# Narrow level products, spread norm operations and a new order of loads in a transformer block with forgetting attention and HGRN2

## What was changed

1. Levels 0 and 1 multiply only the 64 keys that have a partner (the lower ones of each group), out to 64 partitions; level 1's keys are packed into a new tile `key_low`, and the result is copied into `A` by plain copies instead of a predicated one.
2. Half 0's norm operations are spread over the down steps 3 to 8 of product 6, one tile a step, as are the evictions of product 5 and of product 3 that remained.
3. After the last step one weight split and two adds of squares stand ahead of the four last evictions; the second split follows the third eviction. In the mixer's half 1 the units 0 and 1 go through the tiles together; half 1's `norm_sum` and `norm_turn` come at other places in units 1 and 2.
4. In both feed-forwards, pairs 6 to 10 of the down product's loads are issued between the other loads.
5. q's squares come ahead of the forget gate's on ScalarE; triples of the attention's fill are moved to later steps.

```diff
+        NORM_AT = {3: 0, 4: 1, 5: 2, 6: 3, 7: 4, 8: 5}
+        EVICT_LOW = [{3: (0,), 4: (1,), 5: (2,), 6: (3,)}.get(t, ()) for t in range(DT)]
+        EVICT_HIGH = [{7: (0,), 8: (1,), 9: (2,), 10: (3,)}.get(t, ()) for t in range(DT)]
...
 def seven_loads(f):
                 load_E(f, 0)
-                for g in range(4):
-                    load_B22(f, g)
-                load_E(f, 1)
-                for t in range(6, DT):
+                def load_next_pair(t):
                     taken_by_dve(f, 1, t - 6)
                     load_pair(f, t)
+                load_B22(f, 0)
+                load_B22(f, 1)
+                load_next_pair(6)
+                load_next_pair(7)
+                load_B22(f, 2)
+                load_B22(f, 3)
+                load_next_pair(8)
+                load_E(f, 1)
+                load_next_pair(9)
+                load_next_pair(10)
...
 def attention(i, pending):     # TensorE
-                per_step = (8, 1, 2, 2, 2, 3, 3, 3, 3, 4, 3, 4, 3, 2, 2, 2, 2, 4) if pending else \
+                per_step = (8, 1, 2, 2, 1, 3, 3, 2, 4, 4, 3, 4, 3, 2, 2, 2, 3, 4) if pending else \
...
 def level(i, l):
+                rows_ = P // 2 if l < 2 else P
                 for t in range(TT):
-                    last = pe.matmul(ps[:, 2, l % 2, t * 64:(t + 1) * 64], dec[:, (l + 1) % 2, t * P:(t + 1) * P],
+                    keys = key_low[:, t * rows_:(t + 1) * rows_] if l == 1 else dec[:, (l + 1) % 2, t * P:t * P + rows_]
+                    last = pe.matmul(ps[0:rows_, 2, l % 2, t * 64:(t + 1) * 64], keys,
                                      q_up[:, t * 64:(t + 1) * 64], start=True, stop=True)
...
 def mixer_pe():
+                        if hf == 1 and n == 1:
+                            continue
                         for k in range(KD):
                             if n == 0:
                                 pe.wait_ge(norms[1].h, KD * hf + k + 1)
-                            if (hf, n, k) == (1, 2, 4):
+                            if (hf, n, k) == (0, 1, 3):
+                                norm_sum(norms[1], 1, 6)
+                            if (hf, n, k) == (0, 2, 1):
+                                norm_turn(norms[1], 1, 6)
+                            if (hf, n, k) == (1, 2, 6):
                                 pe.wait_ge(a_sq, 1)
                                 token_sums(qk_rms, stage)
-                            last = three_pass(ps[:, n, hf], w_hi[slot][:, k], w_lo[slot][:, k],
-                                              h_hi[:, k, token_half[hf]], h_lo[:, k, token_half[hf]], k == 0, k == KD - 1)
-                            if hf == 0 and (n, k) == (0, KD - 1):
-                                last.then_inc(m_half, 1)
-                                norm_sum(norms[1], 1, 6)
-                            elif hf == 0 and (n, k) == (1, 3):
-                                norm_turn(norms[1], 1, 6)
-                            elif k == KD - 1:
-                                last.then_inc(m_half, 1)
+                            for u, w_slot in ((0, 2), (1, 3)) if hf == 1 and n == 0 else ((n, slot),):
+                                last = three_pass(ps[:, u, hf], w_hi[w_slot][:, k], w_lo[w_slot][:, k],
+                                                  h_hi[:, k, token_half[hf]], h_lo[:, k, token_half[hf]], k == 0, k == KD - 1)
+                                if k == KD - 1:
+                                    last.then_inc(m_half, 1)
...
 def norm_beside_down(f, p, t):     # ScalarE
-                if p == 6 and t >= 7:
-                    norm_high(norms[1], SHM, 0, 2 * t - 14, 2 * t - 12)
+                if p == 6 and t in NORM_AT:
+                    norm_high(norms[1], SHM, 0, NORM_AT[t], NORM_AT[t] + 1)
...
 def attn_square(d):
+                if d == 0:
+                    act.wait_ge(l_P, 6 * (NG - 1) + 2)
...
 def seven_evict(f, p, t):     # VectorE
+                early, late = (EVICT_LOW[t], EVICT_HIGH[t]) if p == 6 and f is ffn1 else ((), ())
+                for d in early:
+                    product(5, d)
+                    made(32 + d)
+                    onto_x(f, bank(KH + d), KH + d, 1)
+                for d in late:
+                    made(24 + d)
+                    onto_x(f, bank(KH + d), d, 1)
+                if f is ffn1 and p == 6:
+                    return
...
 def seven_down(f):     # VectorE
                     seven_lo(f, n // DT, n % DT)
+                    if f is ffn1:
+                        norm_tile_beside(n // DT, n % DT)
                     seven_evict(f, n // DT, n % DT)
...
                 if f is ffn1:
+                    norm_scale(norms[1], 0, 7)
                     mix_lo(0, 1, 2)
-                    mix_lo(1, 0, 3)
-                    for n in range(KH):
-                        add_square(norms[1], 1, n)
+                    norm_low(norms[1], SHM, 0, 6)
+                    norm_low(norms[1], SHM, 0, 7)
+                    add_square(norms[1], 1, 0)
+                    add_square(norms[1], 1, 1)
                 for d in range(KH):
                     dve.wait_ge(*f.seven_down(6, d))
                     dve.wait_ge(*f.ev(40 + d))
                     onto_x(f, bank(d), d, 1)
-                    if f is ffn1 and d:
-                        add_square(norms[1], 1, KH + d - 1)
+                    if f is ffn1:
+                        add_square(norms[1], 1, 2 + d)
+                    if f is ffn1 and d == 2:
+                        mix_lo(1, 0, 3)
+                if f is ffn1:
+                    for n in range(KH + 2, KD - 1):
+                        add_square(norms[1], 1, n)
                 if f is ffn1:
                     add_square(norms[1], 1, KD - 1)
...
+            def norm_tile_beside(p, t):     # VectorE
+                if (p, t) == (6, 2):
+                    norm_scale(norms[1], 0, 0)
+                if p == 6 and t in NORM_AT:
+                    norm_low(norms[1], SHM, 0, NORM_AT[t])
+                    norm_scale(norms[1], 0, NORM_AT[t] + 1)
...
 def level_mul(i, l):
-                dve.tensor_tensor(dv[:, :, 0, :], dv[:, :, 0, :], halves(kk[:, :])[:, :, 0, :], ALU.mult)
+                keys = key_low[:, :].rearrange("p (q r) -> p q r", r=m) if l == 1 else dv[:, :, 0, :]
+                dve.tensor_tensor(keys, dv[:, :, 0, :], halves(kk[:, :])[:, :, 0, :], ALU.mult)
...
 def level_copy(i, l):
+                if l < 2:
+                    for q in range(l + 1):
+                        copied = dve.tensor_copy(A[2 * m * q:2 * m * q + m, :, 2 * m * q + m:2 * m * (q + 1)],
+                                                 ps[m * q:m * (q + 1), 2, l % 2].rearrange("p (t c) -> p t c", t=TT)[:, :, m * q:m * (q + 1)])
+                    copied.then_inc(l_cp, 1)
+                    return
```

More of the change, by code:

```diff
@@ L163, in build @@
         q_up = ov("q_up", [P, S // 2], F32, 64)
+        key_low = ov("key_low", [P, S // 2], F32, 48)
         sig_q, f_cols, v_cols = ov("sig_q", [P, S], F32, 48), ov("f_cols", [P, S], F32, 52), ov("v_cols", [P, S], F32, 74)
@@ L494, in build @@
         n_groups = range(len(GROUPS))
-        PLAIN = [*((("A", g) for g in n_groups)), *(("pair", t) for t in range(6)), ("E", 0), *(("B22", g) for g in range(4)),
-                 ("E", 1), *(("pair", t) for t in range(6, DT)), ("B22", 4), ("B22", 5), *(("A22", g) for g in n_groups),
+        PLAIN = [*((("A", g) for g in n_groups)), *(("pair", t) for t in range(6)), ("E", 0), ("B22", 0), ("B22", 1),
+                 ("pair", 6), ("pair", 7), ("B22", 2), ("B22", 3), ("pair", 8), ("E", 1), ("pair", 9), ("pair", 10),
+                 ("B22", 4), ("B22", 5), *(("A22", g) for g in n_groups),
                  *(("A21", g) for g in range(5)), ("B22again", 0), ("A21", 5), *(("B22again", g) for g in range(1, 6))]
@@ L648, in seven_loads @@
                     load_pair(f, t)
-                load_E(f, 0)
-                for g in range(4):
-                    load_B22(f, g)
-                load_E(f, 1)
-                for t in range(6, DT):
+                def load_next_pair(t):
                     taken_by_dve(f, 1, t - 6)
                     load_pair(f, t)
+                load_E(f, 0)
+                load_B22(f, 0)
[8 more added lines that the diff above has]
+                load_next_pair(10)
                 for g in range(4, 6):
@@ L1458, in seven_down @@
                     mix_hi(0, 1, 1, (s_dlo, f.d0 + 6 * DT + 8), w_slot=2)
+                    norm_high(norms[1], SHM, 0, 6, KD)
                     mix_hi(1, 0, 1, (s_dlo, f.d0 + 6 * DT + 8), w_slot=3)
@@ L1779, in mixer_act @@
                 mix_hi(3, 0, 2, (m_half, 1), w_slot=1)
+                qk_squares(0, 0, 1, 1, None)
                 act.wait_ge(fg_s, 1)
@@ L1786, in mixer_act @@
                 act.activation(fg_l[:, :], fg_l[:, :], ACT.Exp, scale=-1.0).then_inc(fg_s, 1)
-                qk_squares(0, 0, 1, 1, None)
                 act.wait_ge(fg_s, 3)
@@ L1891, in rms_inverse, with norm_tile @@
```

(28 more changed lines are left out.)

## The computation

```python
def _hybrid_mixer(h, w_in, b_fgate, q_g, k_g, attn_out_g, lb, hgrn_out_g, w_out):
    proj = h @ w_in
    ...
    o_a = _forgetting_attention(heads_a(qa), heads_a(ka), heads_a(va), fg + b_fgate, q_g, k_g)
    o_a = _rms(o_a, attn_out_g)
    o_h = _hgrn2(heads_k(qh), heads_k(fh), ih.reshape(B, S, N_HGRN_HEADS, HGRN_VDIM), lb)
    o_h = _rms(o_h, hgrn_out_g.reshape(N_HGRN_HEADS, HGRN_VDIM)).reshape(B, S, D_HGRN)
    o_h = o_h * jax.nn.silu(gh)
    return jnp.concatenate([o_a, o_h], axis=-1) @ w_out

# inside a chunk of _hgrn2 (b: cumulated log decay)
    diff = b[:, :, :, None, :] - b[:, :, None, :, :]
    decay = jnp.exp(jnp.where(causal[:, :, None], diff, -jnp.inf))
    A = jnp.einsum('bhtk,bhsk,bhtsk->bhts', qb, kb, decay)

# reference()
    h = _modulate(x, g_norm1[l], sh1, sc1)
    x = x + FFN_RES * gt1[:, None, :] * _swiglu(h, ffn1_w_in[l], ffn1_w_out[l])
    h = _modulate(x, g_norm_mix[l], shm, scm)
    x = x + gtm[:, None, :] * _hybrid_mixer(h, ...)
    h = _modulate(x, g_norm2[l], sh2, sc2)
    x = x + FFN_RES * gt2[:, None, :] * _swiglu(h, ffn2_w_in[l], ffn2_w_out[l])
```

## Baseline

| | |
|---|---|
| time, median of 3 | 2045.54 us |
| profiled execution | 2041.91 us, span 2040.1 us |
| PE (TensorE matmul) busy | 1978.0 us, 97% |
| DVE (VectorE) busy | 1482.7 us, 73% |
| ACT (ScalarE) busy | 877.1 us, 43% |
| mean granted TensorE clock | 0.984 |

### Profiler output for the unedited kernel

The page is one execution under the profiler, slowest core; times in us unless marked ns, Lnnn a source line. Parts: engine busy times, 40 slices in busy tenths (PEclk is TensorE's granted clock), DMA queues, the critical chain, the costliest instruction groups (busy, mean ns, idle before and its releaser), DMA issues.

```text
span 2040.1 us, 26181 instructions
## 1 busy us (share of the span) xinstructions
PE 1978.0 (97%) x9593; PEld 1650.3 (81%) x9593; DVE 1482.7 (73%) x2099; ACT 877.1 (43%) x1273; POOL 130.9 (6%) x171
## 2 busy tenths in 40 slices
PE   4999999999999899999999999999999999999999
PEld 3888888888788788887888887787788888888887
DVE  5988888785688767677578578749866766656874
ACT  5433333333445466456457457325333333334343
POOL 6000000001030000000000000000000000000300
PEclk7999999999999999999999899899999999999999
DMA  9355455556994310110111011332223223269942
GB/s 361 105 154 175 146 164 163 157 165 195 306 212 106 109 43 22 33 32 22 32 25 28 21 31 34 111 103 83 83 82 93 75 79 93 80 192 317 210 113 83
DMA packets 199743, 236.60 MB, mean 116 GB/s; under 512 B 7412, under 2 KB 137580, under 8 KB 198892
## 3 DMA queue, kind: packets, MB, share of 16 engines
q1 hardware_dynamic: 169892, 161.55, 25.2%
q0 software_dynamic: 22784, 61.09, 12.5%
q10 hardware_dynamic: 6984, 12.86, 1.9%
HBM read 195.36 MB, written 40.11 MB: 115 GB/s over the span
## 4 chain that ended last, share of the span: by engine, by line
PE 80%; DVE 8%; DMA 6%; ACT 4%; issue 2%; SPq 0%; DVEq 0%; ACTq 0%; POOL 0%
PE ps L849 24%; PE ps L851 24%; PE ps L850 24%; PE ps L1126 2%; DMA E<-act_rows 2%; DMA ring<-act_rows 2%; PE ps L1066 1%; DMA ada_second<-in_w_ada_dram 1%; PE ps L1052 1%; DMA act_rows<-act_out 1%; PE ps L1083 1%; PE ps L1082 1%; ACT probs L1598 1%; DVE neg_max L2274 1%; PE ps L864 1%
## 5 line engine op out<-in xcount | busy, mean ns | idle before, releaser
L849 PE MATMUL ps<-h_hi,w_hi 128*128 128x512 f32 x720 | 293.1, 407 | 16.1 <-DVE h_lo L1931 5.7
L851 PE MATMUL ps<-h_hi,w_lo 128*128 128x512 f32 x720 | 286.0, 397 | 0.0
L850 PE MATMUL ps<-h_lo,w_hi 128*128 128x512 f32 x720 | 285.5, 397 | 0.0
L849 PE MATMUL ps<-T_hi,op_hi 128*128 128x512 f32 x640 | 249.8, 390 | 0.0
L851 PE MATMUL ps<-T_hi,op_lo 128*128 128x512 f32 x640 | 249.1, 389 | 0.0
L850 PE MATMUL ps<-T_lo,op_hi 128*128 128x512 f32 x640 | 249.0, 389 | 0.0
L849 PE MATMUL ps<-dop_hi 128*128 128x512 f32 x616 | 241.3, 392 | 2.3 <-DVE dop_lo L2095 2.3
L851 PE MATMUL ps<-dop_hi,dop_lo 128*128 128x512 f32 x616 | 239.9, 389 | 0.0
L850 PE MATMUL ps<-dop_lo,dop_hi 128*128 128x512 f32 x616 | 239.8, 389 | 0.0
L1349 ACT ACTIVATE op_hi<-S_f 128x512 fp32r<-128x512 f32 x160 | 100.8, 632 | 315.2 <-PE ps L851 304.8
L849 PE MATMUL ps<-h_hi,op_hi 128*128 128x512 f32 x480 | 186.8, 389 | 2.1 <-DVE op_lo L2030 2.1
(11 more groups left out here) (321 smaller groups left out, 3540.3 us busy)
## 6 DMA issues: line engine op xcount, KB each, us to landing
ada_ring<-in_w_ada_dram POOLq DMA_DIRECT2D x56, 512.0 KB, 3.8
raw<-in_ffn_w_in_dram SPq DMA_DIRECT2D x44, 512.0 KB, 5.6
raw_odd<-in_ffn_w_in_dram SPq DMA_DIRECT2D x44, 512.0 KB, 6.1
act_rows<-act_out SPq DMA_DIRECT2D x44, 512.0 KB, 3.4
chain<-in_ffn_w_out_dram POOLq DMA_DIRECT2D x30, 512.0 KB, 9.3
raw<-in_w_in_mix_dram SPq DMA_DIRECT2D x29, 512.0 KB, 3.9
chain<-act_rows SPq DMA_DIRECT2D x20, 512.0 KB, 6.0
ring<-in_ffn_w_out_dram SPq DMA_DIRECT2D x20, 512.0 KB, 6.2
```

Source lines behind the costliest of these rows:

```text
L849: pe.matmul(dst, whi, mhi, start=start, stop=False)
L850: pe.matmul(dst, whi, mlo, start=False, stop=False)
L851: return pe.matmul(dst, wlo, mhi, start=False, stop=stop)
```

## Timing with the edit

New time over old: 0.9943, so faster.

The changed kernel takes 2028.03 us (median of 7, 2025.24 to 2032.71); the kernel before, run beside it and before it, 2040.71 us (median of 7, 2033.61 to 2046.08). The ratio is 0.9943, 95% interval [0.9929, 0.9956]: faster by 0.57%, some 11.7 us (the two medians as they stand are 12.7 us apart). The profiled executions differ by a little more, spans of 2026.8 us and 2040.1 us.

The account below looks back on a forecast made before the run. TensorE, busy for 97% of the span, was taken as the bound. Terms of 3.5 + 2 + 3.5 + 2 = 11 us off 2045.5 us, some lost in attention, gave 2035.5 us, between 2029 and 2042 us.

Parts of the forecast that it names:

- one back in attention: In attention, where scores wait for ScalarE: some of the 11 us would be lost, put at 1 us.
- The seam: Between first feed-forward and mixer: TensorE's 5.24 us stall shrinks to under 2 us; 5.5 us with the slow stretch.
- most of the slow stretch behind the stall avoided: Mixer's start: eleven matmuls ran 0.43 us apart instead of 0.24 us; a stall under 2 us avoids most of 2.1 us.
- the date of the eviction: At the seam: VectorE evicts after about 4.8 us of work behind its last split, ending near 702.6 instead of 706.1 us.
- The levels: 64-column levels: weight load sets the pace, so half the columns save up to 0.8 us in each of 8; 3.5 us counted.
- The loads: Down steps of the feed-forwards: pair 6 loaded earlier removes two waits for a split operand, 2.3 us in all.
- The triples: Dealt triples in attention's fill, with the earlier squares: nothing that could be seen, at most 1 us.
- Slower by the lower clock: Down steps and levels: norm operations delay VectorE, thinner TensorE work runs more lower-clock stretches; about 2052 us, chance of slower 0.06.

## Looking back

### Why the prediction was right, and where its steps missed

The forecast added up 11 us in four terms, gave one back in attention and so went from 2045.54 us to 2035.5 us; measured is a ratio of 0.9943, 11.7 us. On the time that the forecast started from that is 2033.9 us, 1.6 us under it. The median itself, 2028.03 us, lies 1 us under the lower end of the range (2029 to 2042 us), since the median of the kernel before was 2040.71 us when it was run more often: the start was 4.8 us too high, the size of the change 1.7 us too small.

**The cause of the outcome.** TensorE, busy for 97% of the time, lost less time at three places, and the gains are nearly alike. The work at the seam between the first feed-forward and the mixer gives 3.5 us by the trace; without it the kernel took 0.9963 of the time before instead of 0.9943, 4 us more. Put alone into the kernel before, it took 0.9991 (interval 0.9975 to 1.0007), so the time by itself shows no gain there, while the trace shows the same 3.5 us. The 64-column levels give 2.8 us by the trace (0.8 us in the first round, 1.0 us in the second and in the third, at the full clock); without them the kernel took 0.9962, also 4 us more, and with them alone 0.9977. The earlier loads of the down products give 3.0 us by the trace (1.9 and 1.1 us). They were not put in or left out alone, but the traces divide by them: in the five with the new order of loads the first down product's matmuls start over 210.6 to 210.7 us and the second's over 215.0 us, in the three with the old order over 211.7 to 212.9 us and 215.8 to 216.3 us. The three parts and the triples sum to 9.6 us. The rest, up to 11.7 us, is less than the interval of the ratio is wide (9.0 to 14.5 us).

**The seam: right in kind, both of its sizes wrong.** The forecast had TensorE's stall at the mixer's start shrink from 5.24 us to under 2 us, as VectorE would end the first of the last four evictions, which frees the mixer's first bank, near 702.6 us instead of 706.1 us; and it had most of the slow stretch behind the stall avoided: 5.5 us in all. The step that failed is the date of the eviction. I had counted 4.8 us of work behind VectorE's last operand split, which was near enough (5.1 us with 0.6 us of waits), and left that split where it was. But the spreading also takes two norm tiles a step out of the last four steps of the down product, so the split starts 7.9 us ahead of the last down matmul instead of 4.6 us, and the eviction waits for its own product: the mixer starts 0.23 us behind the last down matmul, with no stall and at the full clock. With the order of the tail changed and the spreading left out, TensorE waited 2.79 us. The mixer now starts 5.4 us sooner behind the last down matmul and loses no 2.2 us in a slow stretch: at that point the gain is 7.6 us. That a stall of under 2 us avoids most of the slow stretch, as the forecast had it, was not tested, since no stall was left. Of TensorE's waits behind the first 60 us in the eight traces, the twelve of 2.5 to 5.2 us all had a stretch at the lower clock behind them; so had two of the eight of some 2.1 us in the second feed-forward, and neither of the two of 1.6 and 2.0 us in the first down product.

The second miss, in the other direction, is a wait that the forecast did not have (it said only that some gain would be lost in attention, and put 1 us to it). Before TensorE can turn q's root back, ahead of attention, it waits 2.78 us for ScalarE, and it loses about 1.4 us in a stretch at the lower clock behind that. What lies under this is a chain, most of it on ScalarE and VectorE: from the first reading of the forget gate's product to attention's first scores 29.1 to 29.3 us pass, in the kernel before (732.21 to 761.51 us), in the one after (728.01 to 757.10 us) and in the five variants that do not move the turn back. That it is equally long before and after is in part chance. As the seam's part orders the work there, with q's squares ahead of the forget gate's, the chain is by itself some 1.6 us shorter, but ScalarE then waits 1.39 us for k's sums, which TensorE makes behind its own wait; in the variant with the turn back later that wait was gone and the chain took 27.7 us. It has three table loads of 1.28 us, one function after another. The Trainium skill, "ScalarE: Activation LUTs", section "What ACT_TABLE_LOAD costs", gives about 1283 ns for one load; this trace agrees. The page adds a drain of about 1380 ns for every switch to a different set; the traces show none here: the load at 734.03 us starts 0.01 us behind the end of the operation ahead of it, and the next operation 0.01 us behind the load. TensorE's lead of 7.6 us, gained at the seam, is worth only what it moves the start of this chain: the sums for the norm of the second half of the tokens run 6.9 us earlier (707.35 instead of 714.21 us), its root is turned back 5.5 us earlier (712.38 instead of 717.89 us), the forget gate's product is read 4.2 us earlier, since its unit is now made beside another one and ends later for it (VectorE waits 1.29 us for TensorE there), and attention starts 4.4 us earlier; each of these counts 0.95 us that was gained ahead of the seam. With the turn back put four tiles later on TensorE, its waits up to attention came to 3.73 us instead of 3.75 us, at other places, and only 1.3 us, what the slow stretch had cost, was saved.

**The levels: right in kind, 0.7 us too large.** The forecast had it that loading the stationary operand (the keys) into TensorE sets the pace of a level, so that half as many columns give up to 0.8 us a level, 3.5 us in all. Measured are 0.062 us between instructions instead of 0.108 us, 0.74 us off a level's 1.89 us. The matmuls behind a level start 0.62 us earlier, 1.2 us a round, of which 0.2 to 0.4 us are lost again (TensorE's wait for the last level's copy into the causal matrix `A` grew in the first round from 0.59 to 0.95 us); the last round gains nothing, as forecast. The Trainium skill, "TensorE: Matmul & The Clock Gate", section "LDWEIGHTS (loading the stationary operand)", has the load's time go with the number of columns and not with the rows. By its formula, columns over 1.2 in ns, an estimate is 107 ns for 128 columns and 53 ns for 64. The trace agrees for 128 (0.108 us between instructions) and is 0.009 us above it for 64 (0.062 us).

**The loads: right, undersized by 0.7 us.** The forecast was that with part of the operands loaded earlier TensorE's two waits for a split operand in the down products, 2.3 us, go. They are gone, and the down products are shorter by 1.9 us and 1.1 us, as the first matmuls behind each wait had also been slow to start (2.00 us between starts for a wait of 1.61 us).

**The triples: right.** Moving unit matmuls (triples) to later steps of attention was put at nothing that could be seen, at most 1 us; it goes with 0.1 to 0.2 us a round in the second to fourth rounds of attention.

**Slower by the lower clock.** The rival had VectorE fall behind the down steps and TensorE run more stretches at the lower clock. VectorE got ahead of the steps, and TensorE's stretches did not become more: counted against matmuls 0.23 us apart, those at the lower clock cost 10.1 us in the trace before and 7.1 us in the one after.

### What to carry to other kernels

When a stall goes, follow the freed engine to the next chain that it feeds, and count as gain only what that chain's start moves: here 7.6 us at the seam became 3.5 us at attention. Look at how work beside a pipelined loop is spread over its steps, also where the engine has time in sum: here two norm tiles a step in the last four steps put VectorE 3.2 us back at the loop's end, and one tile a step over six earlier ones did not. Compare traces stretch by stretch and take stretches at the lower clock out of both before a difference is given to a cause.

### What the runs showed of the hardware

The granted clock falls to the lower of its two levels (1.2 against 2.4 GHz; 0.50 in the rows of such a stretch, with matmuls 0.43 us apart instead of 0.23 us) in the middle of HGRN2 rounds, where TensorE has no wait ahead of it. Of the 24 rounds one to three of the eight traces 14 have it, each time 2 to 3 us behind the start of the fifth or the sixth level, for 4 to 19 matmuls in a round. With all levels 128 columns wide it is 6 rounds of 9, with the first two narrow 8 of 15.

All 18 such stretches stand at the same kind of place: a level's 16 instructions directly behind 16 matmuls with two moving columns each (token sums), 3.5 us or so of short matmuls in a row. In the kernel before:

```profile
1151.39 1.84 PE L864 MATMUL ps<-block_ones,stage 128*128 128x2 f32 x16
1153.09 1.98 PE L1126 MATMUL ps<-q_up,dec 128*128 128x64 f32 x16
```

Each round has two such places, 48 in all, and 30 of them have no stretch; behind the levels of these rounds that have no token sums ahead of them none was seen. No run took the sums away from a level, so that they bring the clock down is not shown.

At the full clock such a part takes 61.1 to 61.3 us with the narrow levels and 62.1 us with the wide ones, with slow stretches in it up to 66.7 us, and over a whole trace the slow stretches, with those behind waits, cost 4 to 11 us. That is a good part of why executions of one kernel lie up to 14 us apart: of the kernel before, the fastest of 23 took 2036.38 us at a mean granted clock of 0.989 and the slowest 2049.10 us at 0.980. It is also a part of why the two spans differ by 13.3 us where the times differ by 11.7 us.
